# Score rounds from eight-token blocks, and expert outputs gated ahead of a one-hot return

### Which function is being tuned?

```
def hgrn2_chunk_recurrence(q, k, v, log_f):        # 8 heads, width 128; chunks of 64 tokens
    ...
    cum = jnp.cumsum(gc, axis=2)
    diff = cum[:, :, :, None, :] - cum[:, :, None, :, :]
    decay = jnp.where(causal, jnp.exp(jnp.where(causal, diff, 0.0)), 0.0)
    scores = jnp.einsum('bhtk,bhtsk,bhsk->bhts', qc, decay, kc)
    ...

def moe_swiglu(h, router_w, w1, w3, w2):           # 8 experts, 2 for a token, inner width 2816
    ...
    for e in range(N_EXPERTS):
        a = t @ w1[e]
        b = t @ w3[e]
        out = out + gates[:, e:e + 1] * ((jax.nn.silu(a) * b) @ w2[e])
```

### What was edited?

**Mixers.** `LEVELS` begins at 8. Round 0 takes all causal pairs within blocks of eight tokens, by one reference, the block's fourth token: query factor exp(g_t - g_ref), key factor exp(g_ref - g_s). `dve_base_differences` stands in the q loop ahead of the third panel's evacuation, `act_base_factors` behind ScalarE's evacuations of the second and third v panel, `dve_base_factors` behind the split of the last v panel. Rounds 1 to 4 are n = 8, 16, 32, 64, the state across chunks is step 5 (`ACROSS`). `PLACE` names each round's buffer, `READ_BEFORE` the round that must have read it. `STEPS` stays as it is, so steps 6 to 9 hold panels alone.

**Experts.** The gate of each place is a row sum of the transposed gated matrix, taken by ScalarE as it copies (`slot gates`). VectorE makes a 0/1 matrix of it (`SELT`, fp32r). An expert's output is multiplied by its gates on the way out of PSUM, ScalarE writing the rounded part and VectorE the remainder (`YR`). `pe_scatter` and `dve_scatter` run for each expert x, at j = 1 of the next expert, with 16 fp32r matmuls (two parts, eight blocks of 128 channels) in place of 16 fp32 ones for a pair.

```diff
@@ constants @@
-LEVELS = (1, 2, 4, 8, 16, 32, 64)
+BASE = 8
+LEVELS = (8, 16, 32, 64)
+ACROSS = len(LEVELS) + 1
@@ Memory @@
+        self.SELT = rounded("SELT", 8.25, [128, 2, 2, L])
+        self.YR = rounded("YR", 10, [128, 2, D])
@@ level_views and what is new beside it @@
+PLACE = {1: 10, 2: 3, 3: 8, 4: 9, ACROSS: 3}
+READ_BEFORE = {3: 0, 4: 0, ACROSS: 2}
+
+
 def level_views(m, i):
 
-    n = 128 if i == 8 else LEVELS[i - 1]
-    views = [m.buf(b).rearrange("p (c m) -> p c m", m=2 * n) for b in (9 if i % 2 else 8, 0, 1, 2)]
+    n = 128 if i == ACROSS else LEVELS[i - 1]
+    views = [m.buf(b).rearrange("p (c m) -> p c m", m=2 * n) for b in (PLACE[i], 0, 1, 2)]
     return n, slice(0, n), slice(n, 2 * n), views
+
+
+def dve_base_differences(e, k, m, s):
+
+    blocks = [m.buf(b).rearrange("p (c m) -> p c m", m=BASE) for b in (0, 8)]
+    middle = blocks[0][:, :, BASE // 2 - 1:BASE // 2].to_broadcast([128, BUF // BASE, BASE])
+    e.wait_ge(*k.at("sums of log f", s))
+    e.tensor_tensor(blocks[1], blocks[0], middle, ALU.subtract).then_inc(*k.up("dve", "dif", s, 0))
+
+
+def act_base_factors(e, k, m, s, part):
+    if part == 0:
+        e.wait_ge(*k.at("dif", s, 0))
+        e.activation(m.buf(9), m.buf(8), ACT.Exp).then_inc(*k.up("act", "exp up", s))
+    else:
+        e.wait_ge(*k.at("exp up", s))
+        e.activation(m.buf(8), m.buf(8), ACT.Exp, scale=-1.0).then_inc(*k.up("act", "exp", s, 0))
+
+
+def dve_base_factors(e, k, m, s):
+    e.wait_ge(*k.at("exp up", s))
+    e.wait_ge(*k.at("queries", s))
+    e.tensor_tensor(m.buf(9), m.buf(9), m.buf(1), ALU.mult).then_inc(*k.up("dve"))
+    e.wait_ge(*k.at("exp", s, 0))
+    e.tensor_tensor(m.buf(8), m.buf(8), m.buf(2), ALU.mult).then_inc(*k.up("dve", "fac", s, 0))
@@ pe_hgrn @@
-        if i <= 7:
+        if i < ACROSS:
             pe_scores(e, k, m, s, i)
-        if i == 8:
-            e.wait_ge(*k.at("fac", s, 8))
-            P = m.buf(8)
+        if i == ACROSS:
+            e.wait_ge(*k.at("fac", s, ACROSS))
+            P = m.buf(PLACE[ACROSS])
@@ pe_scores @@
-    if i == 0:
-        e.wait_ge(*k.at("keys", s))
-        e.wait_ge(*k.at("queries", s))
-        lhs, rhs = m.buf(2), m.buf(1)
-    else:
-        e.wait_ge(*k.at("fac", s, i))
-        lhs = rhs = m.buf(9 if i % 2 else 8)
+    e.wait_ge(*k.at("fac", s, i))
+    lhs, rhs = (m.buf(b) for b in ((PLACE[i], PLACE[i]) if i else (8, 9)))
@@ act_hgrn @@
+        if h in (1, 2):
+            act_base_factors(e, k, m, s, h - 1)
...
@@ dve_hgrn @@
+        if j == 2:
+            dve_base_differences(e, k, m, s)
         dve_times_norm(e, k, m, s, last, "q", j, m.buf(1)[:, j * 512:j * 512 + 512])
...
+        if h == 3:
+            dve_base_factors(e, k, m, s)
...
@@ dve_factors @@
-    if i >= 3:
-        e.wait_ge(*k.at("sc", s, i - 2, 3))
+    if i in READ_BEFORE:
+        e.wait_ge(*k.at("sc", s, READ_BEFORE[i], 3))
     if n == 128:
         g4 = m.buf(0).rearrange("p (c m) -> p c m", m=128)
-        e.wait_ge(*k.at("exp", s, 7))
+        e.wait_ge(*k.at("exp", s, ACROSS - 1))
@@ pe_moe @@
-            if j == 1 and i == 0 and p > 0:
-                pe_scatter(e, k, m, v, s, p - 1)
+            if j == 1 and x > 0:
+                pe_scatter(e, k, m, v, s, x - 1)
...
-    pe_scatter(e, k, m, v, s, 3)
+    pe_scatter(e, k, m, v, s, 7)
@@ pe_scatter @@
-def pe_scatter(e, k, m, v, s, p):
+def pe_scatter(e, k, m, v, s, x):
+    p, i = divmod(x, 2)
     e.wait_ge(*k.at("free", "sgt", s, p))
     for c2 in range(4):
-        e.wait_ge(*k.at("y", s, 2 * p + 1, c2 // 2))
-        o = pe_take(e, k, m, "back", s, p, c2)
+        e.wait_ge(*k.at("y", s, x, c2 // 2))
+        o = pe_take(e, k, m, "back", s, x, c2)
         for c in range(2):
             ch = 2 * c2 + c
-            for i in range(2):
-                mm = e.matmul(o[:, c * L:(c + 1) * L], v["Y"][:, i, ch * 128:ch * 128 + 128], v["SGT"][p % 2][:, i, :],
-                              start=i == 0, stop=i == 1)
-        mm.then_inc(*k.up("mm", "back", s, p, c2))
+            for part in range(2):
+                mm = e.matmul(o[:, c * L:(c + 1) * L], m.YR[:, part, ch * 128:ch * 128 + 128], m.SELT[:, p % 2, i, :],
+                              start=part == 0, stop=part == 1)
+        mm.then_inc(*k.up("mm", "back", s, x, c2))
@@ act_moe @@
-        if i == 0 and p > 0:
-            e.wait_ge(*k.at("back", s, p - 1, 3))
+        if x:
+            e.wait_ge(*k.at("back", s, x - 1, 3))
         for c in range(2):
             e.wait_ge(*k.at("ey", s, x, c))
-            e.activation(v["Y"][:, i, c * 512:c * 512 + 512], ps(k, m, "ey", s, x, c)[:, :], ACT.Copy).then_inc(
-                *k.up("act", "free", "ey", s, x, c))
-            k.note("act", "y", s, x, c)
+            e.activation(m.YR[:, 0, c * 512:c * 512 + 512], ps(k, m, "ey", s, x, c)[:, :], ACT.Copy,
+                         scale=v["slot gates"][:, p % 2, i:i + 1]).then_inc(*k.up("act", "yh", s, x, c))
@@ act_gather @@
-        e.wait_ge(*k.at("back", s, p - 2, 3))
-    e.activation(v["SGT"][p % 2], ps(k, m, "sgt", s, p)[:, :].rearrange("p (e n) -> p e n", e=2), ACT.Copy).then_inc(
-        *k.up("act", "free", "sgt", s, p))
+        e.wait_ge(*k.at("y", s, 2 * p - 3, 1))
+    for i in range(2):
+        e.activation(v["once more"][:, i, :], ps(k, m, "sgt", s, p)[:, i * L:i * L + L], ACT.Copy,
+                     accum_out=v["slot gates"][:, p % 2, i:i + 1]).then_inc(*k.up("act", "slot gates", s, p))
@@ dve_moe @@
+    dve_turned_places(e, k, m, s, 0)
...
-                dve_scatter(e, k, m, s, p - 1)
+            if j == 1 and x > 0:
+                dve_scatter(e, k, m, s, x - 1)
+            if j == 2 and i == 1 and p < 3:
+                dve_turned_places(e, k, m, s, p + 1)
...
+        for c in range(2):
+            e.wait_ge(*k.at("yh", s, x, c))
+            cs = slice(c * 512, c * 512 + 512)
+            e.scalar_tensor_tensor(m.YR[:, 1, cs], ps(k, m, "ey", s, x, c)[:, :], v["slot gates"][:, p % 2, i:i + 1],
+                                   m.YR[:, 0, cs].bitcast(F32), ALU.mult, ALU.subtract).then_inc(*k.up("dve", "free", "ey", s, x, c))
+            k.note("dve", "y", s, x, c)
+    dve_scatter(e, k, m, s, 7)
@@ new @@
+def dve_turned_places(e, k, m, s, p):
+
+    e.wait_ge(*k.at("slot gates", s, p))
+    if p >= 2:
+        e.wait_ge(*k.at("back", s, 2 * p - 3, 3))
+    src = ps(k, m, "sgt", s, p)[:, :].rearrange("p (e n) -> p e n", e=2)
+    e.tensor_scalar(m.SELT[:, p % 2], src, 0.0, None, ALU.is_gt).then_inc(*k.up("dve", "free", "sgt", s, p))
...
@@ run-time constants @@
-    masks[:, 0] = s == t
+    masks[:, 0] = (s // BASE == t // BASE) & (s <= t)
```

26 lines of the change are left out of this document (12 added, 14 removed).

### What did one profiled run look like?

How to read it: one execution, slowest core, us unless ns; L and a number is a source line. 1 busy time by engine, 2 the same in 40 slices (tenths; PEclk the granted TensorE clock), 3 DMA queues, 4 the chain that set the end, 5 groups by cost and what they waited for, 6 DMA issues and landing times.

```text
span 2902.8 us, 41709 instructions
## 1 busy us (share of the span) xinstructions
PE 2854.7 (98%) x17504; PEld 2519.1 (87%) x17504; DVE 2094.6 (72%) x1937; ACT 1686.4 (58%) x1713; POOL 432.1 (15%) x279
## 2 busy tenths in 40 slices
PE   8999999999999999999999999999999999999999
PEld 8999988999988888888888796888898888796888
DVE  6787676678768888888888685665666576675664
ACT  6446554545657767767767562554855465362552
POOL 1130331113010000000000002231023133002230
PEclk9999999999999999999999999999999999999999
DMA  7444555544449989889989741455455656540553
GB/s 240 158 133 160 183 183 187 189 146 146 160 158 370 352 342 373 347 342 376 348 334 380 249 131 44 147 190 193 153 160 185 197 159 194 196 146 29 160 185 120
DMA packets 359711, 612.93 MB, mean 211 GB/s; under 512 B 11519, under 2 KB 323925, under 8 KB 324576
## 3 DMA queue, kind: packets, MB, share of 16 engines
q1 hardware_dynamic: 355936, 597.99, 59.1%
q10 hardware_dynamic: 3104, 12.10, 1.2%
q0 software_dynamic: 480, 0.12, 0.0%
HBM read 608.99 MB, written 1.05 MB: 210 GB/s over the span
## 4 chain that ended last, share of the span: by engine, by line
PE 96%; DVE 2%; ACT 1%; DMA 1%; issue 0%; POOL 0%; ACTq 0%; SPq 0%; DVEq 0%; POOLq 0%
PE ps L370 21%; PE ps L371 11%; PE ps L357 8%; PE ps L359 8%; PE ps L358 8%; PE ps L1363 5%; PE ps L1365 5%; PE ps L1364 5%; PE ps L1341 3%; PE ps L1339 3%; PE ps L1340 3%; PE ps L1904 2%; PE ps L739 2%; PE ps L1919 2%; PE ps L1413 1%; PE ps L1872 1%
## 5 line engine op out<-in xcount | busy, mean ns | idle before, releaser
L284 DVE TENSOR_TENSOR wlo<-raw,whi 128x2048 fp32r<-128x2048 f32 (+2 forms) x574 | 1326.1, 2316 | 317.9 <-ACT whi L273 299.2
L273 ACT ACTIVATE whi<-raw 128x2048 fp32r<-128x2048 f32 (+2 forms) x574 | 1085.4, 1893 | 244.6 <-PE ps L371 113.5
L370 PE MATMUL ps<-HXB,whi 128*128 128x512 f32 x1760 | 619.2, 397 | 2.7 <-DVE HXB L498 2.7
L357 PE MATMUL ps<-HX,whi 128*128 128x256 f32 x1808 | 521.1, 288 | 17.1 <-DVE wlo L284 12.3
L358 PE MATMUL ps<-HX,whi 128*128 128x256 f32 x1808 | 512.2, 283 | 0.0
L359 PE MATMUL ps<-HX,wlo 128*128 128x256 f32 x1808 | 512.2, 283 | 0.0
L371 PE MATMUL ps<-HXB,wlo 128*128 128x256 f32 x1760 | 490.9, 279 | 0.0
L370 PEld LDWEIGHTS ps<-HXB,whi 128*128 128x128 f32 x1760 | 330.3, 188 | 83.8 <-DVE HXB L498 3.9
L357 PEld LDWEIGHTS ps<-HX,whi 128*128 128x128 f32 x1808 | 347.5, 192 | 23.4 <-ACT HX L574 10.6
L358 PEld LDWEIGHTS ps<-HX,whi 128*128 128x128 f32 x1808 | 347.7, 192 | 3.4 <-issue 3.3
L359 PEld LDWEIGHTS ps<-HX,wlo 128*128 128x128 f32 x1808 | 347.5, 192 | 0.0
(11 more groups left out here) (338 smaller groups left out, 3978.1 us busy)
## 6 DMA issues: line engine op xcount, KB each, us to landing
raw<-in_c_experts SPq DMA_DIRECT2D x264, 1024.0 KB, 4.8
raw<-in_w_in SPq DMA_DIRECT2D x71, 1024.0 KB, 5.1
raw<-in_ff_w_gate SPq DMA_DIRECT2D x44, 1024.0 KB, 5.4
raw<-in_ff_w_up SPq DMA_DIRECT2D x44, 1024.0 KB, 5.3
raw<-in_ff_w_down SPq DMA_DIRECT2D x32, 1024.0 KB, 4.9
raw<-in_dense_w SPq DMA_DIRECT2D x30, 1024.0 KB, 5.3
raw<-in_hy_w_in SPq DMA_DIRECT2D x24, 1024.0 KB, 5.0
raw<-in_ff_w_down SPq DMA_DIRECT2D x16, 768.0 KB, 4.2
```

Of the source, the lines that this page charges most:

```text
L273: e.activation(m.whi[:, i % NSPLIT, 0:n], m.raw[:, i % NRAW, 0:n], ACT.Copy).then_inc(*k.up("act", "hi", i))
L284: e.tensor_tensor(m.wlo[:, i % NRAW, 0:n], m.raw[:, i % NRAW, 0:n], hi, ALU.subtract).then_inc(*k.up("dve", "lo", i))
L357: e.matmul(o, wh, xh, start=first and t == k0, stop=False)
L370: e.matmul(o[:, :], wh, x[:, :, kx + t, :], start=first and t == k0, stop=False)
```

### What were the times without the change?

| | us |
|---|---|
| median of 3 runs | 2899.77 |
| lowest and highest run | 2898.01 and 2901.8 |
| the profiled execution's own time | 2904.63 |
| its span, first to last instruction | 2902.8 |
| TensorE busy with matmuls | 2854.7 (98%) |
| VectorE busy | 2094.6 (72%) |
| ScalarE busy | 1686.4 (58%) |
| GpSimd busy | 432.1 (15%) |
| moved by DMA | 612.93 MB, mean 211 GB/s |

### Faster or slower?

Run time went down by 0.74%.

The changed kernel ran in 2880.11 us (median of 4 runs, 2876.64 to 2885.18), beside 2900.78 for the kernel before on the same chip. The ratio is 0.9926, interval 0.9913 to 0.9939: 20.7 us less. The forecast was 2874.5, range 2866.5 to 2882.0: the sign and the range held, and 25.2 us were expected. The profiled execution, 2885.18 us, is the longest of the four.

What follows compares the result with a forecast made beforehand. TensorE was taken to be nearly all of the chain. Terms -21.4 + 4.4 - 7.3 + 1.35 - 2.2 = -25.2 us took the profiled 2904.63 to 2879.5; less 4.86, 2874.6, rounded to 2874.5, range 2866.5 to 2882.

Steps and rivals of the forecast that it cites:

- Six rounds of 3.57 us: Mixers, TensorE: three score rounds fewer in each of two mixers, all on the chain, 21.4 us removed.
- rival F: Whole kernel: rounds go but another stage takes up their time, 2897 us; chance 0.02.
- Waits of the first rounds, 4.4 us: Mixers: TensorE waits for VectorE before the first three rounds, 2.8 us in mixer 0 and 1.6 in mixer 1.
- Rival B: Mixers: base block ready in time, no waits, 2870 us and to 2866 with better bounds elsewhere; chance 0.22.
- Rival C: Mixers: VectorE sets the pace everywhere, waits of 10 us or a little over, 2880 to 2883 us; chance 0.16.
- Experts' return: Experts' stage: eight returns of 1.92 us replace four of 6.91; seven lie inside the stage, -7.3 us.
- The stretching of three gathers: Experts' stage: VectorE's added adds ahead of the gather make it 0.45 us late, three times, +1.35 us.
- Rival D: Experts' stage: held by VectorE or transfers, gain gone, 2880.5 us, or 2886 with gather waits; chance 0.08.
- The end of that stage: End of the experts' stage: last return's adds done at 1638.5 instead of 1640.76, -2.2 us.
- Rival E: TensorE's clock: eighteen new waits each bring the granted clock down, 3.3 us a fall, 2934 us; chance 0.02.
- The sum: Whole kernel: all terms of mixers, experts and the stage's end together, -25.2 us.
- The correction of 4.86 us: Whole kernel: the profiled execution, 2904.63 us, lies 4.86 above the median, 2899.77; taken off for the final number.

Runs made afterwards that it cites:

- rounds one step later: Changed kernel with every score round and its factors one step of two panels later: 2876.81 us, ratio to before 0.9915.
- mixers only: Kernel before with only the mixers' part of the change, experts as before: 2884.28 us, ratio to before 0.9938.
- experts only: Kernel before with only the experts' part of the change, mixers as before: 2900.12 us, ratio to before 0.9995.
- b not normed: Changed kernel without GpSimd's multiplications of the b panels by the norm, in both mixers: 2874.71 us, a single run.
- sums ahead of the split: Kernel of all three moves, with ScalarE's squares of X waiting only for the last add, not the split behind: 2871.28 us, ratio to before 0.9900.
- last return first: Changed kernel with the last expert's gated copies and adds ahead of the last panel's split and ScalarE's DMA issues: 2875.02 us, ratio to before 0.9901.
- all three moves: Changed kernel with score rounds a step later, last return's work ahead of the split, odd experts' returns behind the gather: 2870.86 us, ratio to before 0.9891.

### Why was the prediction right, step by step?

**Six rounds of 3.57 us: right.** With the waits gone the first gather comes 21.33 us earlier. The products that stayed have their time, and nothing behind took the gain up (rival F).

**Waits of the first rounds, 4.4 us: right in kind and place, too large.** Measured 2.0 us in mixer 0 and 0.4 in mixer 1. The base product's delay by GpSimd was put at 1.3 us, ending at 96.2; it was 1.1, ending at 96.39. In mixer 0 the rounds were held by 0.7, 0.6 and 0.6 us, where 0.5, 1.0 and 1.25 stood. What was mis-sized is VectorE's pace behind the first round. The second round's factors were put at 112.4 and ended at 112.05. For the turn with four of GpSimd's multiplications 16.4 us were put, and from one end of the factors to the next (112.05 to 127.74) it was 15.7. In mixer 1, where the engines stand further ahead, only the third round was held. That no round behind waits was right. Rival B (nothing waits) did not come; it is what happens with GpSimd's b multiplications out of the way. Rival C is excluded by the fourth and fifth rounds, which are 15.09 apart, and by rounds one step later.

**Experts' return: right.** A return is 1.91 us for a forecast of 1.92, and the stage up to the last expert's matmuls is 6.4 us shorter for a forecast of 5.95. The stretching of three gathers was 1.1 us in all (from first to last start 4.0, 4.0 and 4.4 before, 4.5 in each after) where 1.35 stood, and it goes if the adds stand behind. Rival D did not come: an expert without gather takes 94.6 us, which is the 92.7 of the last one before and one return.

**The end of that stage: this term of -2.2 us is wrong, it measured 0 at the last add.** Two of its times failed. The low parts were to start 2.6 us behind the last matmul; they started 3.5 behind, since the `wlo` ahead of them was not where it had been: ScalarE's `whi` had waited for the transfer that landed at 1605.88, and it came only 24.45 us earlier than its counterpart, while TensorE came 25.4 earlier. That counterpart, on ScalarE in the kernel before:

```profile
1630.36 1.92 ACT L273 ACTIVATE whi<-raw 128x2048 fp32r<-128x2048 f32 x1 [1.09 <-DMA raw<-in_hy_w_in]
```

And the product was put at 1.7 us at the clock of the other seven; behind an idle time of 3.92 us it ran at the lower one, 3.75. Moving the low parts ahead of the split shows both: wait 0.76, product 2.15. The term also looked at the wrong thing: the sums behind follow the return's start, and there the kernel is 22.0 us ahead of before and the sums 24.7, since 8.6 us lie between the two where it was 11.4.

**What lies behind it was not in the sum.** The square sums came 0.7 us less early than the last expert's matmuls, and the second block's first FFN 1.6 us less early than the sums. The trace reads the lower clock for 13.7 us from 1609.9 on, against 6.8 us from 1642.7 before, and for 6.8 us at 1732.8 where it was 3.4 at 1758.8. Some 1.3 of the 1.6 us are lost about 1733 to 1740. In mixers only it was 3.4 and 3.4, in experts only 13.7 and 3.4. Rival E had the mechanism and the price of a fall, but eighteen places for it. The short waits in mixers and gathers brought no fall: the granted clock reads 1.00 from 15.9 to 828.2 and from 835.1 to 1609.9 in the kernel after, and the 6.8 us between them, at the first gather, stand in the kernel before too. Of the places that the change made wait, one brought a fall, the last return.

The page TensorE: Matmul & The Clock Gate of the Trainium skill (A second HAM failure mode: psum-queue depth-cycling) speaks of frequent small idles between groups that bring the clock down. Here waits of 0.3 to 0.4 us before rounds did not; one of 3.92 did, and that is no small one.

**The sum.** Predicted: -17.0 in the mixers, -5.95 in the experts, -2.2 at their end, -25.2. Measured at the square sums: -19.0, -6.4 and +0.7, -24.7. That this is so near is luck in part: the mixers gained 2.0 us more than forecast, the end of the stage 2.9 less. At the end of the span 19.7 are left, with as many FFNs at the slower pace as before, and 20.7 in the medians. The missing term is the clock: of the 5.0 us between -24.7 and -19.7, 1.6 are lost behind the stage, and 3.1 before and in the fourth FFN, where the lower clock is read for 3.4 us at 2302.8 and again at 2316.5, and nowhere in that stretch before. Two windows there, after first and then before:

```profile
2302.00:2308.00 6.00, 5.13 (x16) 0.72 0.46 162
2316.00:2322.00 6.00, 5.89 (x25) 0.72 0.01 3
```

```profile
2324.00:2330.00 6.00, 4.50 (x21) 1.00 0.61 182
2338.00:2344.00 6.00, 6.00 (x34) 1.00 0.08 13
```

These two stretches stand in both profiled executions of the kernel after, in experts only, in b not normed and in sums ahead of the split, and in none of the other seven kernels, before's among them. The work there is the same in all of them; what brings the clock down there wasn't found. So it is not shown that the change causes them: experts only is one of the five, last return first and all three moves are not. The correction of 4.86 us from the profiled execution to the median held, since the profiled execution of the kernel after too lies 5.1 us above its median.

### What carries over to other kernels?

When matmuls leave the chain, look at where the engine that feeds the first of them stands, and give that place one step more of distance: in this kernel it was worth all of the 2.4 us of waits. A term for the end of a stage should hold the transfer that paces it, the clock at which the product runs behind a wait, and what the next stage's first instruction follows: here a product of 3.75 us behind a wait of 3.92 ended no earlier than one of 7.14 behind 0.48, and the next stage followed its start. Judge parts worth 2 us by the starts of the same work in two traces, up to the point where two executions of one kernel still agree, since the intervals of these medians are 6 to 12 us wide.
